# Hybrid DeltaNet block on eight cores: order of head zero's preparation

**Profile.** The page is one execution under the profiler, slowest core; times in us unless marked ns, Lnnn a source line. Parts: engine busy times, 40 slices in busy tenths (PEclk is TensorE's granted clock), DMA queues, the critical chain, the costliest instruction groups (busy, mean ns, idle before and its releaser), DMA issues.

```text
span 393.7 us, 9035 instructions; the slowest of 8 cores (387.4 to 393.7 us)
## 1 busy us (share of the span) xinstructions
PE 355.1 (90%) x3666; PEld 306.8 (78%) x3666; DVE 239.1 (61%) x551; ACT 179.6 (46%) x357; POOL 153.0 (39%) x184
## 2 busy tenths in 40 slices
PE   0689999499999999999988989997999999999992
PEld 0345888478888787887888878896999999999991
DVE  6899897786785857859585654324533444333333
ACT  1794247124635364343643616413544444444443
POOL 8308554930692416900043120022044444444440
PEclk9999999699999989999999999999999999999998
DMA  7941100100660004000034220999699999999001
GB/s 190 333 166 56 54 2 1 53 2 3 204 226 2 2 2 159 2 2 4 2 108 122 76 75 4 272 331 373 231 325 323 325 315 318 315 315 345 10 0 53
DMA packets 13033, 56.13 MB, mean 143 GB/s; under 512 B 1728, under 2 KB 3008, under 8 KB 9920
## 3 DMA queue, kind: packets, MB, share of 16 engines
q1 hardware_dynamic: 12704, 55.40, 41.9%
q10 hardware_dynamic: 288, 0.16, 0.3%
HBM read 55.03 MB, written 0.52 MB: 141 GB/s over the span
## 4 chain that ended last, share of the span: by engine, by line
PE 72%; DVE 11%; DMA 8%; ACT 4%; issue 3%; SPq 1%; DVEq 0%
PE ps L1559 23%; PE ps L1871 20%; DMA ring<-in_w_down 5%; PE ps L1463 3%; DMA big<-in_xT 3%; DVE rstd_row L1030 3%; PE ps L1423 3%; PE ps L1424 2%; PE ps L1425 2%; PE ps L1570 2%; PE ps L1633 2%; PE ps L1612 1%; PE ps L1522 1%; PE ps L1515 1%; PE ps L1643 1%
## 5 line engine op out<-in xcount | busy, mean ns | idle before, releaser
L656 POOL TENSOR_TENSOR slab_lo<-ring,slab_hi 128x1024 fp32r<-128x1024 f32 x22 | 51.9, 2358 | 99.2 <-ACT slab_hi L929 99.2
L1871 PEld LDWEIGHTS ps<-kv,ring 128*128 128x128 f32 x672 | 78.3, 190 | 1.8
L1871 PE MATMUL ps<-kv,ring 128*128 128x130 f32 x672 | 78.6, 274 | 0.0
L1388 DVE SCALAR_TENSOR_TENSOR raw<-ps,cols,raw 128x128 f32<-128x128 f32 x84 | 29.5, 351 | 52.2 <-ACT raw L917 50.7
L1559 PE MATMUL ps<-xw_hi,slab_hi 128*128 128x512 f32 (+1 forms) x120 | 49.2, 410 | 0.0
L1559 PE MATMUL ps<-xw_hi,slab_lo 128*128 128x512 f32 (+1 forms) x120 | 47.8, 399 | 0.0
L1559 PE MATMUL ps<-xw_lo,slab_hi 128*128 128x512 f32 (+1 forms) x120 | 47.6, 397 | 0.0
L552 POOL TENSOR_TENSOR gam<-gam,beta_m 128x256 f32<-128x256 f32 x16 | 11.4, 745 | 67.1 <-ACT gam L746 67.1
L917 ACT ACTIVATE raw<-ps,cols 128x128 f32<-128x128 f32 x42 | 19.2, 457 | 34.3 <-PE ps L1871 34.3
L412 DVE SCALAR_TENSOR_TENSOR kv<-raw,cols,kv 128x1023 f32<-128x1023 f32 (+2 forms) x24 | 32.5, 1356 | 0.3
L929 ACT ACTIVATE slab_hi<-ring 128x1024 fp32r<-128x1024 f32 x22 | 22.9, 1042 | 12.4 <-DMA ring<-in_w_down 12.4
(11 more groups left out here) (309 smaller groups left out, 724.3 us busy)
## 6 DMA issues: line engine op xcount, KB each, us to landing
ring<-in_w_up SPq DMA_DIRECT2D x22, 1024.0 KB, 7.4
ring<-in_w_down SPq DMA_DIRECT2D x22, 512.0 KB, 8.3
stage<-in_w_in SPq DMA_DIRECT2D x20, 512.0 KB, 4.3
big<-in_xT SPq DMA_DIRECT2D x8, 512.0 KB, 12.6
big<-in_w_out SPq DMA_DIRECT2D x1, 2560.0 KB, 14.8
big<-in_w_out SPq DMA_DIRECT2D x1, 1536.0 KB, 10.6
xwn<-in_xT SPq DMA_DIRECT2D x1, 520.0 KB, 6.5
inverse<-in_final_norm_w SPq DMA_DIRECT2D x1, 512.0 KB, 24.5
```

The costliest lines, as they stand in the source:

```text
L656: pool_.tensor_tensor(down_lo[:, g % 2, :], ring_down(g), down_hi[:, g % 2, :].bitcast(F32), ALU.subtract)\
L1388: dve.scalar_tensor_tensor(y, up[:, LEAD - tap:WIN - tap], cols[:, c + LEAD - tap:c + LEAD - tap + 1], y, ALU.mult, ALU.add)\
L1871: last = pe.matmul(bank(up_bank(g, e))[:, 0:WIN], ring_up(g)[:, e, k, :], h2[:, k, :] if g else x2_w[k], start=(k == 0), stop=(k == KT - 1))
```

**Timings so far.**

- time, median of 3 runs: 396.83 us (396.41 to 411.29)
- the profiled execution's own time: 395.42 us
- its span, slowest core: 393.7 us (cores 387.4 to 393.7)
- busy, PE / DVE / ACT / POOL: 90% / 61% / 46% / 39%
- chain that ended last: PE 72%, DVE 11%, DMA 8%, ACT 4%, issue 3%
- DVE rstd_row L1030 (sum of squares) on that chain: 3%

**Computes.**

```python
h = rmsnorm(x, norm1_w)                       # x * rsqrt(mean(x*x) + eps) * w
proj = h @ w_in                               # q, k, v, z, beta, decay, pool columns
q, k, v = split(silu(causal_dwconv(proj[:, :c_q], conv_w)))      # four heads of 128
q = l2norm(q) * 128 ** -0.5
k = l2norm(k)
beta, g = sigmoid(b_raw), -exp(a_log) * softplus(a_raw + dt_bias)
G = cumsum(g)                                 # within each chunk
gamma = exp(where(incl, G_i - G_j, -inf))
a_mat = where(strict, (k @ k.T) * beta * gamma, 0) + eye        # per chunk, then solved
sol = triangular_solve(a_mat, [v * beta, k * beta * exp(G)])
# a scan over the chunks gives o; then output projection, residual, gated MLP, final norm
```

**Modification.** The weighting of x's window on GpSimd waits for the last addition of the sum of squares instead of the last square. The filler behind the sums of squares of k is 9 passes instead of 14; the five others are run at the end of the start. The product of the decays signals once for each half, and VectorE takes the first half when it is there. The table beg and `scale_columns(0)` are made behind `x0(0)` instead of ahead of it.

```diff
--- before.py
+++ after.py
@@ -538,7 +538,7 @@
                 pool_.wait_ge(S["sc_dve"], 6)
                 pool_.wait_ge(S["consts_done"], 4)
                 if h:
-                    pool_.wait_ge(S["gamb_done"], h)
+                    pool_.wait_ge(S["gamb_done"], 2 * h)
                 for odd in range(2):
                     pool_.tensor_tensor(b3(beta_m[:, halfc(odd)]), bc(even_odd(beta[:, h, :])[:, odd, :], P),
                                         bm(m_strict[:, odd, :], TT // 2), ALU.mult).then_inc(S["beta_m_done"], 1)
@@ -550,7 +550,8 @@
                     pool_.wait_ge(S["gam_exp"], 2 * h + 1 + n // 2)
                     c = piece(n)
                     last = pool_.tensor_tensor(gam[:, c], gam[:, c], beta_m[:, c], ALU.mult)
-                last.then_inc(S["gamb_done"], 1)
+                    if n % 2:
+                        last.then_inc(S["gamb_done"], 1)
                 pool_.wait_ge(S["gwin_exp"], h + 1)
                 pool_.tensor_tensor(b3(gti), b3(gwin[:, 0, :]), bm(m_le[:, :], 2), ALU.mult)\
                     .then_inc(S["gti_done"], 1)
@@ -587,7 +588,7 @@
 
 
             pool_.wait_ge(S["cols_in"], 16)
-            pool_.wait_ge(S["sq_x"], KT)
+            pool_.wait_ge(S["ssum_step"], KT - 1)
             pool_.tensor_tensor(xwn[:, :, :], x_in_sb[:, :, R0:SEQ], bc(cols[:, COL_NORM1:COL_NORM1 + KT], PROJ), ALU.mult)\
                 .then_inc(S["xwn_done"], 1)
             pool_.wait_ge(S["mask_done"], 2 + LEVELS)
@@ -1163,7 +1164,7 @@
                     dve.tensor_tensor(q_out[:, h % 2, :, :], q_out[:, h % 2, :, :],
                                       r_q.unsqueeze(1).to_broadcast([P, 2, WIN]), ALU.mult).then_inc(S["qn_done"], 1)
                 elif step == "kk":
-                    dve.wait_ge(S["gamb_done"], h + 1)
+                    dve.wait_ge(S["gamb_done"], 2 * h + 1)
                     lmat = lmats[h % 2]
                     if h > 1:
 
@@ -1172,6 +1173,7 @@
                     dve.wait_ge(S["kk_mm"], 2 * h + 1)
                     dve.tensor_tensor(lmat[:, :], bank(PREP_BANKS[0]), gam[:, halfc(0)], ALU.mult).then_inc(S["l_done"], 1)
                     dve.wait_ge(S["kk_mm"], 2 * h + 2)
+                    dve.wait_ge(S["gamb_done"], 2 * h + 2)
                     dve.tensor_tensor(gam[:, halfc(1)], bank(PREP_BANKS[1]), gam[:, halfc(1)], ALU.mult)\
                        .then_inc(S["l_done"], 1)
                     dve.wait_ge(S["l_done"], 3 * h + 2)
@@ -1181,12 +1183,6 @@
 
             for step in PREP:
                 prep(0, step)
-                if step == "sumsq_q":
-                    dve.wait_ge(S["ex_done"], 1)
-                    dve.wait_ge(S["beta_tabs"], 2 + HEADS)
-                    dve.tensor_tensor(beg[:, :, :], beta_in[:, :, :], ex[:, 0, :, :], ALU.mult).then_inc(S["sc_dve"], 1)
-                    dve.wait_ge(S["sc_dve"], 15)
-                    scale_columns(0)
                 evacuate_to(STARTUP_EVAC[step])
                 if step == "decay":
                     conv_taps(dve, 0, "v", taken)
@@ -1275,6 +1271,11 @@
 
             dve.wait_ge(S["masks_c"], 4 * QUADS)
             x0(0)
+            dve.wait_ge(S["ex_done"], 1)
+            dve.wait_ge(S["beta_tabs"], 2 + HEADS)
+            dve.tensor_tensor(beg[:, :, :], beta_in[:, :, :], ex[:, 0, :, :], ALU.mult).then_inc(S["sc_dve"], 1)
+            dve.wait_ge(S["sc_dve"], 15)
+            scale_columns(0)
             evacuate_to(PASS_END[0])
             held = ""
             for h in range(HEADS):
@@ -1905,7 +1906,7 @@
 
 BA_AT, STARTUP_FIRST = 33, 51
 
-STARTUP_FILL = {"sumsq_k": 14, "decay": 6, "decay_win": 4, "kk": 6, "sumsq_q": 0}
+STARTUP_FILL = {"sumsq_k": 9, "decay": 6, "decay_win": 4, "kk": 6, "sumsq_q": 0}
 STARTUP_EVAC = {"sumsq_k": FIRST + 1, "decay": FIRST + 2, "decay_win": FIRST + 2, "kk": FIRST + 2, "sumsq_q": FIRST + 2}
```

**After the run.** Change in run time: -0.52%.

The changed kernel takes 394.66 us (median of 21 runs) beside 397.11 us for the kernel before (21 runs): a ratio of 0.9948, 95% interval 0.9932 to 0.9964. That is 2.1 us less (1.4 to 2.7), faster beyond the interval, and less than half of the 4.9 us forecast (by ratio 0.988). In some executions of either kernel one die ran at a lower clock and the time was 3 to 11% longer; they count in the medians and not in the ratio.

A forecast was written before the change was run, and what follows sets the result against it. It took a chain over several engines, not TensorE's work, as the bound: 396.8 us less 3.4 for the operands and 1.5 for the clock gives 391.9, predicted as 392.0 us, range 389.5 to 395.0.

The forecast's parts named there:

- 3.4 for the operands: Before level one: passes taken from the filler, signalling by halves and tables behind `x0` bring TensorE's operand forward, together 3.4 us.
- The tables behind x0: Chain from the first table to `x0`: 2.1 us leave it; the tables return behind the operand, where VectorE has room.
- Nine passes for 14 and the product in halves: Before level one: five filler passes fewer, 1.2 us, and VectorE starting on half the product; both edits counted as 1.3 us.
- Full clock at level one: TensorE after 2 us idle instead of 5.22: clock probably stays full, worth up to 2.8 us, counted as 1.5.
- What VectorE takes back: At level one: VectorE arrives later than TensorE with the tables and the update, giving back about 1.2 us.
- The weighting of x: Two VectorE additions beside GpSimd's product: the collision moves to the next VectorE work, TensorE gains some tenths at most; counted nothing.
- case for a clock that falls all the same: TensorE at level one: the clock falls despite the shorter idle time; the kernel then takes 393.4 us.
- worst case: Later weighting delays GpSimd's masks, tables collide with first kT products, clock unchanged: all gain returned, 397.3 us; slower by over 2% 0.03.

**Why the prediction was right in part, and too large.**

The main cause of the measured outcome: the change brings the operands of TensorE's first product of level one forward, by 2.8 us where the clock does not interfere (43.0 us instead of 45.8, three of eight cores) and by 1.8 in the mean of the cores, and TensorE's clock adds nothing to this. All such times count, on each core, from the start of VectorE's product that makes the last low part of x (xw_lo), which comes before anything that was changed. On the five other cores the clock now falls to half near 40 us, behind a new wait of 0.60 us, and costs 1.5 us. And behind level one VectorE, which now has the tables to make, sets the next step, so that a full clock would not have helped. Measured: 0.9948 of the time before (0.9932 to 0.9964), 2.1 us less; forecast were 4.9, 3.4 for the operands and 1.5 for the clock.

- **The tables behind x0, forecast 2.1 us: right at level one, not behind it.** The tables stood for 2.1 us in the chain that leads to the operand. With this part alone level one came at 43.69 instead of 45.78 us on every core, 2.1 us. But the tables did not find free room behind the operand. There the chain runs over them on VectorE, and the next operands from VectorE, the scaled copies of k, come late: TensorE's wait for them, before the transposes of v, is 1.01 us in the mean of the cores instead of 0.46, and 1.12 with this part alone. In the kernel's time this part alone measured 1.1 us less (0.9971, interval 0.9948 to 0.9994).
- **Nine passes for 14 and the product in halves, forecast 1.3 us: 0.75 at the matrix, more in the time.** The decays' exponentials did start 1.2 us earlier (31.58 instead of 32.75, with the weighting of x put back), as five of 14 passes in 3.39 us say. The matrix was complete only 0.75 us earlier (38.24 instead of 38.99). The earlier exponentials let GpSimd's product of the decays start while VectorE is still at its convolution step: that step takes 1.79 us where it took 1.27, the product 3.79 where it took 2.81, and VectorE's list, ending with its reciprocals, is done just as the matrix's first product starts. This is nearly all the passes: with 14 of them put back and the halves kept, the matrix came 0.76 us later. The halves were not tried alone; in two kernels with 14 passes and the late weighting of x, one with the halves and one without (the tables, in which they differ too, come behind the matrix), it is complete at 39.06 and 39.22 us on the cores without the early half clock. With 14 passes put back the whole gain was gone (1.0010, interval 0.9988 to 1.0031), 2.4 us for a part that the order of work puts at 0.76. Half of the cores then have the low clock at level one for twice as long; why is open, as the same wait of 3.12 us before level one, with the tables moved alone, did this on no core.
- **Full clock at level one, forecast 1.5 us: the step that failed.** The prediction said that after 2 us of idle the clock stays at full, that this is worth 2.8 us, and that VectorE, arriving late with the tables, takes about 1.2 of it back. The idle time did shrink, to 2.26 us, and the clock fell all the same, on every core of the changed kernel, for 3.4 us where it had been 6.8 on seven cores. It also fell elsewhere. Counted in stretches of 3.4 us over the eight cores, there are seven fewer at level one and three fewer later, but five more near 40 us and five more near 95 us: 25 before, 25 after, 10.7 us of half clock per core in both. The mean granted clock over the runs was 0.982 to 0.983 before and 0.982 after. What VectorE takes back was mis-sized too. With the weighting of x put back, the clock stayed full behind level one on 7 of 16 cores, in two profiled executions, after the same 2.2 to 2.3 us of idle. On none of them were the transposes of v earlier for it: they start at 52.12 to 52.17 us there and at 52.14 to 52.17 us on the eight cores with a 3.4 us stretch at level one, as TensorE waits 1.48 us for VectorE instead of 0.98 to 1.04. So with the tables there, VectorE takes back all that a full clock gives beyond the short stretch. (The one core left had 6.8 us at half clock, and they start at 52.88.) The forecast's figure of 1.2 us was an estimate without a number of the profile behind it.
- **The weighting of x, forecast nothing: it costs at level one.** The collision with VectorE moved as the prediction said: the two additions took 2.55 instead of 4.31 us, and two additions of 8 columns behind them took 2.20. The Trainium skill, "SBUF — State Buffer", section "Who interferes with whom", says that a VectorE instruction with two SBUF inputs and a GpSimd instruction that reads SBUF exclude each other, and that the one issued second waits for all of the other; the trace agrees, with VectorE's tiny addition lasting until GpSimd's product ends at 32.48. What the prediction left out: TensorE, set free 0.76 us earlier, runs ahead of VectorE, whose next product (wT) comes 0.3 us later than before. So TensorE waits 0.60 us in front of 16 products of 8 columns, and on five of eight cores the clock falls to half behind them: 51 passes take 13.58 us instead of 12.04. Put back alone, with the rest of the change kept, no core had this in two profiled executions, level one came at 42.94 us on all of them instead of 43.96 in the mean, and the time was 0.9922 of before (0.9878 to 0.9965) and, with more runs, 0.9937 (0.9913 to 0.9961). Made alone it was 1.0017 (0.9991 to 1.0043), with the early half clock on three of eight cores and level one 0.73 us later. In the kernel's time all these point to a cost, but their intervals include none.
- **Is it the gap? In part.** With the gap filled by three passes and the weighting left in its new place, the early half clock was gone from all cores, so the gap is needed for it. It is not enough: with the gap, 13 of 24 cores had it. And with the gap filled four cores had half clock about 14 us later, behind products of one column, and the time was 0.9964 (0.9937 to 0.9990). Removing one such place does not by itself remove the loss.
- **The range.** It ran from 389.5 to 395.0 us against 396.8; as ratios 0.982 to 0.995. The measured 0.9948 is at its very edge. The prediction's own case for a clock that falls all the same, 393.4 us or 3.4 less, is also above the 2.1 measured: it had no term for a new drop on the way to level one. Its worst case names 397.3 us for a gain that is all returned, which by its own sum is 396.8.

With the weighting of x put back the kernel is 2.84 us ahead at level one, and its granted clock (0.986) is 0.3 to 0.4% above that of before, an estimated 1.1 to 1.5 us of 390. It measured 2.5 and 3.1 us less, not the 3.9 to 4.3 that the two add up to. Most of the difference is found at the transposes of v: there its lead is 3.0 to 3.1 us in the mean of the cores, as most of the half clock that it saves lies just ahead of that wait for VectorE.

Open: why the clock falls near 95 us on six cores of the changed kernel and on one of before. It goes together with what happened earlier on the same core. In all the kernels but one, a core that had 3.4 us of half clock in its first stretch behind 40 us had a second one 66 to 70 us after the start of the count in 31 of 44 cases, a core that had 6.8 us in none of 12. With the weighting moved alone, though, six of eight cores with 6.8 us had it. No run tried this place.

**What to carry to other kernels.**

A stretch of small products next to a short wait is a place where TensorE's clock may fall, and moving work in front of it can create one: after each change look at the granted clock on all the cores, not on the slowest alone. In this kernel such a drop of 3.4 us cost 1.5 us where TensorE had no wait behind it to absorb it, and nothing where a wait for VectorE followed. So ask of every gain in clock what the next operand waits for. When an engine is set free earlier, ask first whether its next operand comes earlier too; otherwise the gain is a gap. Passes taken from a filler are best read from what sets the end of the step they were hiding, here VectorE's own list of work. And work moved behind an operand is free only until the next operand that comes from the same engine.

**What was not expected of the hardware.**

- The clock fell to half after a wait of only 0.60 us followed by products of 8 columns: in the three kernels with that wait (the changed one, the changed one with 14 passes, the kernel before with the weighting moved alone) on 13 of 24 cores; without the wait, in the kernel before, the one with the tables moved alone and the two profiled executions with the weighting put back, on none of 32.
- It stayed full over that stretch on the 11 other cores, with the same instructions in the same order and the same wait (0.58 to 0.60 us), so the trace of one core neither shows nor excludes it.
- A like thing holds for the wait of 2.2 to 2.3 us before level one: behind it the clock fell on all eight cores of the changed kernel, and stayed full on 7 of 16 with the weighting of x put back.
- The spans of the cores go with it: in the changed kernel cores 1 and 7, with 6.8 us at half clock, took 386.8 and 386.3 us, cores 3, 5 and 6, with 13.7 us, 391.4 to 392.2 us.
